# Loads of past values issued by ScalarE instead of SyncE in an attention kernel's sample units

**Trace summary.** One profiled execution on the slowest core, in us unless ns is written; L12 is line 12 of the kernel. 1 busy time (PEld: TensorE's weight loads), 2 busy tenths in 40 slices (PEclk: granted clock), 3 DMA queues, 4 the chain that ended last, 5 costly groups with the idle time before them and its releaser, 6 DMA issues.

```text
span 2674.0 us, 44692 instructions
## 1 busy us (share of the span) xinstructions
PE 2581.2 (97%) x17578; PEld 2496.6 (93%) x17578; DVE 1237.7 (46%) x1342; ACT 954.2 (36%) x1127; POOL 286.9 (11%) x314
## 2 busy tenths in 40 slices
PE   8799999999999999899999989899999999999996
PEld 6799999999999999799996679699999999999996
DVE  6654444444444444634535644644444444444445
ACT  3344334323433333422323533444244334323332
POOL 2420000000000001300001311400000000000012
PEclk9899999999999999999999989999999999999998
DMA  6524444344444444344462354244444444444443
GB/s 246 184 87 141 155 159 157 136 162 156 157 149 164 142 147 155 105 149 150 144 235 76 112 190 141 88 148 147 156 167 141 159 155 157 134 163 157 157 144 115
DMA packets 77587, 400.16 MB, mean 150 GB/s; under 512 B 8188, under 2 KB 18812, under 8 KB 46050
## 3 DMA queue, kind: packets, MB, share of 16 engines
q1 hardware_dynamic: 76962, 390.06, 42.8%
q0 software_dynamic: 576, 9.47, 1.0%
HBM read 391.80 MB, written 15.82 MB: 152 GB/s over the span
## 4 chain that ended last, share of the span: by engine, by line
PE 90%; DVE 5%; SPq 2%; DMA 1%; issue 1%; ACT 1%; POOL 0%; DVEq 0%; ACTq 0%
PE ps L1129 28%; PE ps L1131 28%; PE ps L1130 28%; DVE y L670 2%; SPq L326 1%; PE ps L1196 1%; PE ps L1285 1%; DVE w_lo L648 1%; PE ps L1358 1%; DVE winB L709 1%; DVE x_lo L662 1%; PE ps L1153 1%; DVE winA L709 0%; DMA pastK<-win_k_dram 0%; DVE r L656 0%
## 5 line engine op out<-in xcount | busy, mean ns | idle before, releaser
L1129 PE MATMUL ps<-x_hi,w_hi 128*128 128x320 f32 x3696 | 1143.4, 309 | 2.0 <-DVE x_lo L974 1.0
L1130 PE MATMUL ps<-x_lo,w_hi 128*128 128x320 f32 x3696 | 1142.8, 309 | 0.0
L1131 PE MATMUL ps<-x_hi,w_lo 128*128 128x320 f32 x3696 | 1142.7, 309 | 0.0
L648 DVE TENSOR_TENSOR w_lo<-w_raw,w_hi 128x2048 fp32r<-128x2048 f32 (+1 forms) x365 | 753.3, 2064 | 643.7 <-ACT w_hi L438 643.7
L438 ACT CAST w_hi<-w_raw 128x2048 fp32r<-128x2048 f32 (+1 forms) x365 | 625.3, 1713 | 533.8 <-PE ps L1131 494.5
L1129 PEld LDWEIGHTS ps<-x_hi,w_hi 128*128 128x128 f32 x3696 | 694.5, 188 | 2.6 <-issue 2.5
L1130 PEld LDWEIGHTS ps<-x_lo,w_hi 128*128 128x128 f32 x3696 | 694.5, 188 | 0.0
L1131 PEld LDWEIGHTS ps<-x_hi,w_lo 128*128 128x128 f32 x3696 | 694.5, 188 | 0.0
L1129 PE MATMUL ps<-hid_hi,w_hi 128*128 128x320 f32 x1408 | 435.1, 309 | 0.0
L1130 PE MATMUL ps<-hid_lo,w_hi 128*128 128x320 f32 x1408 | 435.1, 309 | 0.0
L1131 PE MATMUL ps<-hid_hi,w_lo 128*128 128x320 f32 x1408 | 435.1, 309 | 0.0
(11 more groups left out here) (222 smaller groups left out, 1498.2 us busy)
## 6 DMA issues: line engine op xcount, KB each, us to landing
w_raw<-w_in_dram SPq DMA_DIRECT2D x176, 1024.0 KB, 4.9
w_raw<-w_out_dram SPq DMA_DIRECT2D x128, 704.0 KB, 4.0
w_raw<-w_kv_dram SPq DMA_DIRECT2D x24, 1024.0 KB, 4.9
w_raw<-w_q_dram SPq DMA_DIRECT2D x17, 1024.0 KB, 4.9
w_raw<-w_o_dram SPq DMA_DIRECT2D x16, 1024.0 KB, 4.8
win_out_dram<-win_kv_dram POOLq DMA_DIRECT2D x8, 992.0 KB, 5.5
rowsK<-cmp_data_dram SPq DMA_DIRECT2D x16, 256.0 KB, 9.1
w_raw<-w_pool_dram SPq DMA_DIRECT2D x4, 1024.0 KB, 7.1
```

The costliest lines, as they stand in the source:

```text
L648: V.tensor_tensor(w_lo[:, slot, 0:width], w_raw[:, slot, 0:width], w_hi[:, slot, 0:width].bitcast(F32), ALU.subtract).then_inc(lo_made, 1)
L1129: M(out, wh, xh[:, k, :], start=(k == 0), stop=False)
L1130: M(out, wh, xl[:, k, :], start=False, stop=False)
L1131: last = M(out, wl, xh[:, k, :], start=False, stop=(k == kt - 1))
```

**Timings so far.**

| what | us |
|---|---|
| time, median of 3 runs (lowest to highest) | 2671.97 (2668.32 to 2673.74) |
| the profiled execution's own time | 2675.79 |
| its span | 2674.0 |
| TensorE busy | 2581.2 (97%) |
| VectorE busy | 1237.7 (46%) |
| ScalarE busy | 954.2 (36%) |
| GpSimd busy | 286.9 (11%) |

**Task.**

```python
def _sel_sample(q, sel, new_rows, cache_slc_kv, page_table, qpos, rel_bias):
    def one(a):
        qb, sb, nb, pt = a
        past = cache_slc_kv[pt].reshape(-1, 2, N_KV_HEADS, HEAD_DIM)
        rows = jnp.concatenate([past, nb], axis=0)[None]
        return _sel_attend(qb[None], _to_blocks(rows), sb[None], qpos, rel_bias)[0]
    return lax.map(one, (q, sel, new_rows, page_table))
...
win_rows = jnp.concatenate([state_win_kv, kv_s[:, :, 2]], axis=1)
...
lambda q: jnp.einsum('bhgqk,bkhd->bqhgd',
                     _attn_probs(q, win_rows[:, :, 0], qpos_s, kpos_w, rel_bias, wmask).astype(win_rows.dtype),
                     win_rows[:, :, 1])
...
o = gates[:, :, 0] * o_c + gates[:, :, 1] * o_s + gates[:, :, 2] * o_w
```

**Modification.** The three transfers of a sample's past values are issued by ScalarE. Samples 0 and 1 are loaded behind the exponentials of steps 0 and 16, the later ones behind `out_rows` of the unit that frees the buffer. The transfers themselves, the buffers and the waits on `o_made` are the same; the loads of keys stay where they were.

```diff
 (SyncE)
         load_keys(0)
-        load_values(0)
         sp.wait_ge(crow_sum, 2)
         panel(P_WO, 0, w_o[0], PW)
         sp.wait_ge(s_read, NH // 2)
         load_keys(1)
         sp.wait_ge(s_read, NH)
-        load_values(1)
-
         for b in range(2, DB + 3):
             if b < DB:
                 load_keys(b)
             if b == 4:
                 sp.wait_ge(o_made, NH)
                 panel(P_WO + 1, 0, w_o[1], PW)
-            if b >= 5:
-                load_values(b - 3)
 (ScalarE)
+        def page(p):
+            return act.value_load(pgs[0:1, p:p + 1], min_val=0, max_val=slc_kv.shape[0] - 1)
+
+        def load_values(b):
+
+            if b >= 2:
+                act.wait_ge(o_made, NH + b - 1)
+            for p in range(NPG):
+                act.dma_start(pastV[b % 2][:, 0, p, :], slc_kv[page(b * NPG + p), :, 1, :]).then_inc(pastV_in[b % 2], 16)
+            act.dma_start(pastV[b % 2][:, 1, :, :], win_kv[b, :, 1, :].rearrange("(t p) n -> p t n", p=P)).then_inc(pastV_in[b % 2], 16)
+
...
                 exps(s)
             if NH + 3 <= s < UNITS + 3:
                 out_rows(s - 3)
+                if s - 1 - NH < DB:
+                    load_values(s - 1 - NH)
+            if s == 0:
+                load_values(0)
+            if s == NH:
+                act.wait_ge(s_read, NH)
+                load_values(1)
             if s == UNITS:
                 act.wait_ge(s_made, UNITS)
                 hi_split(P_WO, 0)
```

**Effect.** Change in run time: +0.19%.

| | us |
|---|---|
| before, median of 20 runs (lowest to highest) | 2670.94 (2668.32 to 2674.62) |
| after, median of 20 runs (lowest to highest) | 2676.78 (2673.05 to 2679.6) |
| ratio after to before, 95% interval | 1.0019 (1.0012 to 1.0025) |
| the profiled execution after, and its span | 2677.41, 2675.6 |

The kernel became slower by 0.19%: by the ratio about 5.1 us (3.2 to 6.7), while the two medians differ by 5.8 us. The two profiles differ by 1.6 us of span only.

The account below looks back on a forecast made before the run. No engine was taken as full in the sample units; three queues take turns in a loop. 4.6 us or less won against some 6 to 7 us given back: plus 2 us on 2672, so 2674 us, range 2667 to 2681.

Parts of the forecast that it names:

- ScalarE's waits in the tail absorb the rest: Last steps, without exponentials: beyond one to two us for first and last load, ScalarE's waits there take up the delay.
- A step with a load can't be shorter than 6.7 us: Sample-unit loop: ScalarE's 4.06 us of work plus 2.65 us of load; three steps go from 19.4 to 20.1 us.
- Fewer waits for keys: Sample units: keys leave SyncE up to 2.65 us sooner, so most of TensorE's 4.6 us of waits should go.
- The strongest way to the other side: ScalarE issues cost 1 us a set or fall into waits; steps of 5.1 us, 2666 us; no chance of its own.
- The way to a slower kernel: Queue backs up under an issue and holds ScalarE for 4 us: 2682 us; slower outcomes in all got chance 0.21.

**Why the prediction was right or wrong.**

The forecast was 2674 us in a range of 2667 to 2681, slightly slower; measured were 2676.78 us against 2670.94 (1.0019, 1.0012 to 1.0025). Direction and range held, but not for the reasons forecast. The forecast added 0.7 us over three steps of the sample units and one to two for the first and the last set; measured, the loop of the units (output copy of unit 16 to that of unit 21) became 1.3 us shorter and the stretch behind it 3.6 us longer. That the total came out near is luck.

**The main cause is one of the eight sets.** The last set of values is issued by ScalarE just ahead of the first high part (`w_hi`) of the output projection's weights. It keeps ScalarE idle for 2.45 us there, and `w_hi`, VectorE's `w_lo`, the low part of an output behind it, the outputs of the last units and the first weight product all move by that: from the output copy of unit 21 to the first product 16.82 us instead of 14.30. TensorE meanwhile is at 1.2 GHz and stays there further into the output projection, which makes the first tile (first product to the copy of its result) 1.0 us longer (10.00 against 9.04 us). Together that is 3.5 of the 3.6 us by which the stretch from that copy to the end grew. With that set alone put back on SyncE the kernel took 2671.88 us (0.9998 of before); with that set alone moved to ScalarE 2675.88 us (1.0015); with all sets on ScalarE but the last one issued behind `w_hi` 2672.13 us (0.9997).

**"ScalarE's waits in the tail absorb the rest": the step that failed.** The tail is the last steps, in which no exponentials are left. The forecast booked one to two microseconds for the first and the last set together and looked for the last one's price at the outputs of the last unit, which need its values. No output waited for values in the trace after. What did wait was the work behind the set in ScalarE's queue. ScalarE's idle time in the tail (5.16 and 3.54 us before the last two output copies) lies at the end of the chain that `w_hi` starts: a delay ahead of `w_hi` moves those waits along and is not taken up by them (after the change they are 5.16 and 3.55 us). The page "PSUM — Partial Sum Buffer" of the Trainium skill, section "Engine vs sequencer instructions", states that ScalarE's queue is strictly first in, first out, and the trace agrees: the 2.45 us of idle time ahead of `w_hi` are filled by the set issued in front of it.

**"A step with a load can't be shorter than 6.7 us": mis-sized.** The steps with a load, from the high part of one output to that of the next, measured 6.23 us once, then 5.41, 5.15 and 5.29 us. The forecast added a whole set (2.65 us) to ScalarE's 4.06 us of work. But the first page read and issue of a set go out while the exponentials ahead of it still run (issued at 1541.05 us, copy only at 1541.66), and part of what is left falls into the wait for the turned output. So the three steps that took 19.4 us before took 15.85 us and not the 20.1 forecast.

**Fewer waits for keys: right, and given back.** TensorE's waits for keys fell from 4.6 to 0.5 us. The intervals between the output copies of units 16 to 21 show where that went:

| | 16-17 | 17-18 | 18-19 | 19-20 | 20-21 | sum |
|---|---|---|---|---|---|---|
| before | 5.32 | 4.61 | 6.42 | 8.49 | 3.79 | 28.63 |
| before, a second trace | 5.32 | 4.61 | 7.90 | 6.94 | 3.77 | 28.54 |
| after | 6.60 | 6.23 | 5.41 | 5.15 | 3.98 | 27.37 |

The two intervals in which TensorE waited for keys (18-19 and 19-20) shrank by 4.4 us; the two before them, where the keys had long been there, grew by 2.9 us, with ScalarE idle behind its issues (2.50 and 2.16 us ahead of the high parts at 1537.83 and 1544.06). The 1.3 us left, with 0.2 lost at 20-21, are not clear of what the loop does by itself: with only the last set on ScalarE, so that it issued nothing in the loop, the loop took 27.36 us too, and with the other seven sets on ScalarE 28.44 us.

**The strongest way to the other side** (a set costs 1 us or falls into waits, steps of 5.1 us, four long steps give back 6 us, 2666 us) came true in its condition but not in its time. Three steps fell to 5.2 to 5.4 us, but the first two intervals grew, and the stretch behind the loop, which it left out, took 3.6 us. Its 6 us don't follow from the rows either: three steps of 5.1 us instead of 19.4 us give back 4.1 us, and 3.6 were measured.

**The way to a slower kernel** (the queue backs up and an issue holds ScalarE for 4 us, 2682 us) did not come: the longest idle time behind a set in the sample units was 2.50 us (3.04 us with only the last set on ScalarE). One part of it showed: an issue of the window's values took 1.21 us once, at 1542.81 us, and 0.46 to 0.69 otherwise.

**What stays open.** The traces account for 3.6 us behind the loop (against a second trace of before the whole span is 3.9 us longer) of 5.1 us timed. Why TensorE's clock came back later in the two traces with the delay is not shown. The rest is within the interval of the timed ratio (3.2 to 6.7 us) and was not followed further.

**What to carry to other kernels.**

An issue of transfers on a computing engine costs what stands behind it in that engine's queue, not what the engine's busy share suggests: here ScalarE was 36% busy, seven sets showed no cost (ratio 0.9989 to 1.0007 without the eighth), and the eighth, ahead of the first work of the next stage, cost 4.0 us when it was moved alone. Before a load is moved to such a queue, look at each place where it lands for what comes next, and put it behind the work that others wait for; where the engine still works on instructions in front of an issue, part of it can be hidden, as under the exponentials here. A wait that vanishes from the list is a gain only if the interval between two marks of the loop has become shorter.

**What the runs showed of the hardware.**

Issuing is about as dear on ScalarE as on SyncE: a set holds the queue from its first page read to its last issue for some 2.3 to 2.7 us (before, SyncE: 1542.00 to 1544.65; after, ScalarE: 1562.75 to 1565.03, counted from within its first page read). About half of it is the reads of two page numbers: on ScalarE the second read starts at 1563.50 and its issue, 0.35 us long, at 1564.19.

Keys also took longer to land with the values on ScalarE. Medians in us from issue to landing, 1505 to 1580 us:

| kernel | a page of keys, 256 KB | the window's keys, 512 KB |
|---|---|---|
| before | 3.4 | 5.1 |
| before, a second trace | 4.2 | 5.5 |
| only the last set of values on ScalarE | 3.9 | 5.3 |
| all sets on ScalarE (the change) | 4.9 | 6.0 |
| the change, last set back on SyncE | 4.8 | 6.0 |
| the change, last set behind `w_hi` | 4.7 | 6.3 |

The three kernels with seven or eight sets on ScalarE lie above the three others, by 0.5 us or more; two traces of the same kernel differ by up to 0.8 us, so the size is rough. Whether the second queue does it, or only that keys and values go out closer together, no run separates. The Trainium skill's page "DMA: Bandwidth & Descriptors", section "Rules for kernel authors", says that spreading transfers over several issuing engines gives no bandwidth and saves only issue time. The longer landings fit that; the mean rate (212 GB/s in both, before and after) is no test of it, since nearly the same bytes were moved in the same 75 us.

A delay of 2.5 us ahead of a stage that TensorE bounds cost 3.5 us up to the first tile's result. After the change TensorE began that stage at 1579.25 us and its first product shorter than 0.47 us came at 1585.01, 5.8 us later; before the change it took from 1578.70 to 1582.33, 3.6 us. The granted clock over 1579 to 1585 us was 0.50 after and 0.71 before. In the two traces with the delay the first tile took 9.96 and 10.00 us, in the four without it 8.96 to 9.10.
